# One transformer layer in fp32: the first feed-forward starts from a feature-major copy of x, with pair 0 in native fp32

**Profile.** How to read it: one execution, slowest core, us unless ns; L and a number is a source line. 1 busy time by engine, 2 the same in 40 slices (tenths; PEclk the granted TensorE clock), 3 DMA queues, 4 the chain that set the end, 5 groups by cost and what they waited for, 6 DMA issues and landing times.

```text
span 2350.2 us, 31176 instructions
## 1 busy us (share of the span) xinstructions
PE 2313.1 (98%) x10979; PEld 1931.1 (82%) x10979; DVE 1561.4 (66%) x1983; ACT 847.5 (36%) x1229; POOL 804.9 (34%) x557
## 2 busy tenths in 40 slices
PE   6999999999999999999999999999999999999998
PEld 5888888888878888888888887788888888888887
DVE  6766666577754785785696594742686666567677
ACT  5333333243564224324224322512343333333443
POOL 5554545200423213223223235223555454550002
PEclk9999999999999999999999999999999999999999
DMA  4333334466842122123122135444323333327576
GB/s 147 90 112 89 117 93 124 151 195 209 267 142 54 28 87 85 27 74 97 30 73 82 55 108 181 145 158 152 108 77 107 110 91 112 89 94 253 164 224 232
DMA packets 237765, 283.88 MB, mean 121 GB/s; under 512 B 11061, under 2 KB 164179, under 8 KB 234835
## 3 DMA queue, kind: packets, MB, share of 16 engines
q1 hardware_dynamic: 231123, 269.80, 36.6%
q10 hardware_dynamic: 6528, 12.58, 1.4%
HBM read 209.47 MB, written 72.88 MB: 120 GB/s over the span
## 4 chain that ended last, share of the span: by engine, by line
PE 67%; DVE 2%; DMA 1%; issue 1%; ACT 0%; POOL 0%; POOLq 0%; ACTq 0%; DVEq 0%; SPq 0%
PE PU L660 10%; PE PU L662 10%; PE PU L661 10%; PE PU L791 4%; PE PU L792 4%; PE PU L793 4%; PE PG L980 2%; PE PU L892 2%; PE PU L894 2%; PE PU L893 2%; PE PG L792 2%; PE PG L791 2%; PE PG L793 2%; PE PG L894 1%; PE PG L892 1%; PE PG L893 1%
## 5 line engine op out<-in xcount | busy, mean ns | idle before, releaser
L660 PE MATMUL PU<-XH,w_h 128*128 128x512 f32 x992 | 394.6, 398 | 5.6 <-POOL w_l L2321 3.5
L662 PE MATMUL PU<-XH,w_l 128*128 128x512 f32 x992 | 387.5, 391 | 0.0
L661 PE MATMUL PU<-XL,w_h 128*128 128x512 f32 x992 | 387.4, 391 | 0.0
L2326 POOL TENSOR_TENSOR ws<-pw,ws 128x512 fp32r<-128x512 f32 x176 | 251.6, 1432 | 214.7 <-ACT ws L1262 214.7
L2066 DVE SCALAR_TENSOR_TENSOR PG<-ub,cw,PG 128x512 f32<-128x512 f32 x464 | 308.1, 753 | 6.0 <-issue 6.0
L2321 POOL TENSOR_TENSOR w_l<-w_raw,w_h 128x2048 fp32r<-128x2048 f32 (+1 forms) x39 | 174.8, 4483 | 314.2 <-ACT w_h L1162 314.2
L660 PEld LDWEIGHTS PU<-XH,w_h 128*128 128x128 f32 x992 | 187.1, 189 | 48.2 <-POOL w_l L2321 7.0
L2326 POOL TENSOR_TENSOR ws<-s_sum,ws 128x512 fp32r<-128x512 f32 x126 | 165.6, 1323 | 178.3 <-ACT ws L1262 178.3
L662 PEld LDWEIGHTS PU<-XH,w_l 128*128 128x128 f32 x992 | 187.0, 188 | 39.7
L661 PEld LDWEIGHTS PU<-XL,w_h 128*128 128x128 f32 x992 | 187.1, 189 | 38.2 <-issue 0.5
L2376 POOL TENSOR_SCALAR st<-st 128x1 f32<-128x1 f32 (+1 forms) x48 | 19.9, 414 | 474.7 <-ACT junk L1195 194.8
(11 more groups left out here) (332 smaller groups left out, 5397.4 us busy)
## 6 DMA issues: line engine op xcount, KB each, us to landing
pw<-in_ffn_w_in SPq DMA_DIRECT2D x88, 512.0 KB, 5.8
f_raw<-f_d SPq DMA_DIRECT2D x154, 256.0 KB, 3.2
f_raw<-in_ffn_w_out SPq DMA_DIRECT2D x132, 256.0 KB, 4.0
w_raw<-in_w_mix_in SPq DMA_DIRECT2D x50, 512.0 KB, 4.7
f_d<-s_buf SPq DMA_DIRECT2D x22, 1024.0 KB, 5.0
f_d<-hid SPq DMA_DIRECT2D x22, 512.0 KB, 2.6
x_d<-FACC SPq DMA_DIRECT2D x16, 512.0 KB, 2.9
gate_d<-tmp ACTq DMA_DIRECT2D x16, 512.0 KB, 2.8
```

Of the source, the lines that this page charges most:

```text
L660: pe.matmul(dst, hi(k), xh(k), start=(n == 0), stop=False)
L661: pe.matmul(dst, hi(k), xl(k), start=False, stop=False)
L662: last = pe.matmul(dst, lo(k), xh(k), start=False, stop=(n == KT - 1))
L2326: PT(ws[:, i, 1, :, :], form_source(name, par), ws[:, i, 0, :, :], ALU.subtract).then_inc(form_lo, 1)
```

**Timings so far.**

| | us |
|---|---|
| time, median of 3 runs (lowest to highest) | 2352.23 (2350.86 to 2353.56) |
| profiled execution, span | 2350.2 |
| TensorE busy | 2313.1 (98%) |
| VectorE busy | 1561.4 (66%) |
| ScalarE busy | 847.5 (36%) |
| GpSimd busy | 804.9 (34%) |
| first matmul or transpose starts | 16.65 |
| first product of pair 2 starts | 77.34 |
| first product of pair 3 starts | 97.58 |

**Computes.**

```python
def rms_norm(x, g):
    y = x * lax.rsqrt(jnp.mean(x * x, axis=-1, keepdims=True) + EPS)
    return y * g

def swiglu_ffn(h, w_in, w_out):
    gate, up = jnp.split(h @ w_in, 2, axis=-1)
    return (jax.nn.silu(gate) * up) @ w_out

x = x + 0.5 * rms_norm(swiglu_ffn(rms_norm(x, ffn1_pre_g), ffn1_w_in, ffn1_w_out), ffn1_post_g)
x = x + rms_norm(token_mixer(rms_norm(x, mix_pre_g), ...), mix_post_g)
x = x + 0.5 * rms_norm(swiglu_ffn(rms_norm(x, ffn2_pre_g), ffn2_w_in, ffn2_w_out), ffn2_post_g)
```

**Modification.** The host hands x in a second time, laid out feature-major (`c_xt`, by half and by 128 features), and the gains, biases and conv taps already as columns. Pair 0 becomes four blocks of eight native fp32 matmuls on raw x, with the gain multiplied into pair 0's weights; the norm's row scale is built by squares, a sum over features (`x_mean`), a power and a spread over partitions (`x_spread`), and multiplied into pair 0's outputs. The feature-major x is then normalised in place (`xt_norm`), split into hi and lo, and subtracted in place into T1 to T4 by GpSimd (`xt_sum`). Pair 1 is computed without the scheme (`pair_block`, 24 matmuls a block). The first feed-forward has no transposes any more; the second keeps its front. The diff, cut to its core (TensorE, ScalarE, VectorE, GpSimd, then the loads and the host):

```diff
@@ TensorE @@
+            def raw_block(up, half, bank, halfway=None):
+
+                dst = BANK[bank][0]
+                for k in range(KT):
+                    if k == 4 and halfway:
+                        halfway(half)
+                    if up == 0:
+                        pe.wait_ge(w0_ready, 1 + k // 4)
+                        pe.wait_ge(xt_in[half][xt_part(half, k)], 16)
+                    elif k == 0:
+                        pe.wait_ge(w0_ready, 3)
+                    last = pe.matmul(dst, pw[:, 0, up, k, :], XT[:, k, half * HALF:(half + 1) * HALF],
+                                     start=(k == 0), stop=(k == KT - 1))
+                last.then_inc(p_done, 1)
+
...
+            def x_mean(half):
+
+                pe.wait_ge(xsq_sum, 7 * half + 7)
+                for c in range(4):
+                    last = pe.matmul(BANK["YW"[half]][1][:, c:c + 1], s_x[:, half, c * P:(c + 1) * P], ones_m[:, 0:1],
+                                     start=True, stop=True)
+                last.then_inc(x_var, 1)
+
+
+            def x_spread(half):
+
+                pe.wait_ge(x_diag, half + 1)
+                pe.matmul(BANK["YW"[half]][1], ones_m[:, :], diag_x[:, half, :], start=True, stop=True).then_inc(x_rows, 1)
+
+
+            def pair_block(up, half, bank):
+
+                if up:
+                    pe.wait_ge(hid_ready, half + 1)
+                dst = BANK[bank][1]
+                for part in range(2):
+                    form, slot = FRONT_W0[2 * up + part]
+                    xform = f"B{part + 1}{half + 1}"
+                    hi, lo = XF[xform]
+                    w = SLOTS.index(slot)
+                    pe.wait_ge(form_lo, forms_done(0, 1, form))
+                    for k in range(4):
+                        pe.wait_ge(x_lo, fills_of(0, xform) + k + 1)
+                        pe.matmul(dst, ws[:, w, 0, k, :], hi[:, k, :], start=(part + k == 0), stop=False)
+                        pe.matmul(dst, ws[:, w, 0, k, :], lo[:, k, :], start=False, stop=False)
+                        last = pe.matmul(dst, ws[:, w, 1, k, :], hi[:, k, :], start=False, stop=(part + k == 4))
+                last.then_inc(p_done, 1)
+
+            def first_phase():
+
+                pe.wait_ge(const_set, 3)
+                raw_block(0, 0, "X")
+                x_mean(0)
+                raw_block(1, 0, "Y", x_spread)
+                raw_block(0, 1, "Z")
+                x_mean(1)
+                raw_block(1, 1, "W", x_spread)
+                pair_block(0, 0, "X")
+                pair_block(1, 0, "Y")
+                pair_block(0, 1, "Z")
+                pair_block(1, 1, "W")
...
@@ ScalarE @@
+            def first_front():
+
+                act.wait_ge(cols_in, 16)
+                for half in range(2):
+                    for k in range(KT):
+                        x_square(half, k)
+                copy_row(0)
+                raw_gate(0)
+                form0(0)
+                xt_fill("B11")
+                form0(1)
+                xt_fill("B21")
+                form0(2), form0(3)
+                copy_row(1)
+                raw_gate(1)
+                xt_fill("B12")
+                xt_fill("B22")
+                pair_gate(0)
+                xt_fill("T1")
+                xt_fill("T3")
+                pair_gate(1)
+                form(0, "A11", 2, 0, None, products_done(0, 1, "G11"))
+                form(0, "S2", 2, 0)
+                xt_fill("T2")
+                form(0, "S1", 2, 0)
+                form(0, "A12", 2, 0, None, products_done(0, 1, "G11"))
+                xt_fill("T4")
+                form(0, "S3", 2, 0, None, products_done(0, 1, "U11"))
+                form(0, "S4", 2, 0)
+                form(0, "A22", 2, 0, None, products_done(0, 1, "U11"))
+                act.wait_ge(o_stored, 32)
@@ VectorE @@
+            def x_eps_add(half):
+
+                dve.wait_ge(x_var, half + 1)
+                TS(st[:, 8 * half:8 * half + 4], BANK["YW"[half]][1][:, 0:4], EPS, None, ALU.add).then_inc(x_eps, 1)
+
...
+            def x_diagonal(half):
+
+                dve.wait_ge(x_rstd, half + 1)
+                for c in range(4):
+                    last = TS(diag_x[:, half, c * P:(c + 1) * P], ident[:, :], st[:, 8 * half + 4 + c:8 * half + 5 + c],
+                              float(D), ALU.mult, ALU.mult)
+                last.then_inc(x_diag, 1)
+
...
+            def xt_norm(form, k):
+
+                half, k0 = XT_PLACE[form]
+                x = XT[:, k0 + k, half * HALF:(half + 1) * HALF]
+                STT(x, x, cols[:, V_FFN1 + k0 + k:V_FFN1 + k0 + k + 1], x_row[:, half, :], ALU.mult, ALU.mult)\
+                    .then_inc(x_norm, 1)
+
+            def xt_rest(form, k):
+
+                half, k0 = XT_PLACE[form]
+                dve.wait_ge(x_hi, 4 * XT_FILLS.index(form) + k + 1)
+                hi, lo = XF[form]
+                TT_(lo[:, k, :], XT[:, k0 + k, half * HALF:(half + 1) * HALF], hi[:, k, :], ALU.subtract).then_inc(x_lo, 1)
+
+            def xt_form(form):
+
+                half = XT_PLACE[form][0]
+                dve.wait_ge(p_done, products_done(0, 0, f"U0{half}"))
+                xt_norm(form, 0)
+                for k in range(1, 4):
+                    xt_norm(form, k)
+                    xt_rest(form, k - 1)
+                xt_rest(form, 3)
+
+            def raw_hidden(half):
+
+                dve.wait_ge((gated0, gated1)[half], 1)
+                buf = (sb1, u3)[half][:, 0, :]
+                TT_(buf, buf, x_row[:, half, :], ALU.mult).then_inc(g_half, 1)
+                dve.wait_ge(g_half, half + 1)
+                TT_(buf, BANK["YW"[half]][0], buf, ALU.mult).then_inc(hid_ready, 1)
+
...
+            def first_front():
+
+                dve.wait_ge(cols_in, 16)
+                dve.wait_ge(w0_in, 16)
+                w0_scale(0)
+                dve.wait_ge(gate_full[0], 16)
+                w0_scale(1)
+                for k in range(1, 6):
+                    xsq_add(0, k)
+                dve.wait_ge(up_full[0], 16)
+                w0_scale(2)
+                xsq_add(0, 6), xsq_add(0, 7)
+                x_eps_add(0)
+                for k in range(1, 4):
+                    xsq_add(1, k)
+                dve.wait_ge(ident_in, 16)
+                x_diagonal(0)
+                for k in range(4, 8):
+                    xsq_add(1, k)
+                g_scale(0)
+                xt_form("B11")
+                xt_form("B21")
+                raw_hidden(0)
+                x_eps_add(1)
+                x_diagonal(1)
+                g_scale(1)
+                xt_form("B12")
+                xt_form("B22")
+                raw_hidden(1)
+                sums(0, 2, 0, 1)
+                for k in range(4):
+                    xt_rest("T1", k)
+                pair_hidden(0)
+                for k in range(4):
+                    xt_rest("T3", k)
+                for k in range(4):
+                    xt_rest("T2", k)
+                pair_hidden(1)
+                for k in range(4):
+                    xt_rest("T4", k)
...
@@ GpSimd @@
+            def xt_sum(form):
+
+                dst, a, b, ready = {"T1": ("B11", "B12", "B11", "B12"), "T3": ("B12", "B22", "B12", "B22"),
+                                    "T2": ("B22", "B22", "B11", "B22"), "T4": ("B21", "B21", "B22", "B21")}[form]
+                for k in range(4):
+                    out, x, y = [XT[:, XT_PLACE[f][1] + k, XT_PLACE[f][0] * HALF:(XT_PLACE[f][0] + 1) * HALF]
+                                 for f in (dst, a, b)]
+                    pool.wait_ge(x_norm, fills_of(0, ready) + k + 1)
+                    pool.wait_ge(x_lo, fills_of(0, dst) + k + 1)
+                    if form == "T3":
+                        pool.wait_ge(x_t, k + 1)
+                    elif form != "T1":
+                        pool.wait_ge(x_t, 4 * XT_SUMS.index(form) + k - 3)
+                    PT(out, x, y, ALU.subtract).then_inc(x_t, 1)
+
+            def first_front():
+
+                x_pow(0)
+                form_rest(0, "A11", 1, 1), form_rest(0, "A12", 1, 1)
+                x_pow(1)
+                form_rest(0, "A21", 1, 1, "S3"), form_rest(0, "A22", 1, 1)
+                xt_sum("T1")
+                xt_sum("T3")
+                form_rest(0, "A11", 2, 0), form_rest(0, "S2", 2, 0)
+                xt_sum("T2")
+                form_rest(0, "S1", 2, 0), form_rest(0, "A12", 2, 0)
+                xt_sum("T4")
+                form_rest(0, "S3", 2, 0), form_rest(0, "S4", 2, 0), form_rest(0, "A22", 2, 0)
+
...
@@ loads @@
+            sp.dma_start(cols[:, 0:VROWS], cols_c).then_inc(cols_in, 16)
+            sp.dma_start(pw[:, 0, 0, 0:4, :], w1v[:, 0:4, 0:P]).then_inc(w0_in, 16)
+            load_xt(0, 0)
+            sp.dma_start(pw[:, 0, 0, 4:8, :], w1v[:, 4:8, 0:P]).then_inc(gate_full[0], 16)
+            load_xt(0, 1)
+            load_xt(0, 2)
+            load_xt(0, 3)
+            up_raw(0, w1v, 0)
+            load_xt(0, 4)
...
@@ host @@
```

(200 more changed lines are left out.)

307 lines of the change are left out of this document (144 added, 163 removed).

**Estimate beforehand.** TensorE (98% busy) bounds the kernel, VectorE and GpSimd its next stage: pair 0 ends near 44 us, 48 us of queue follow, P2 starts near 93, 7 us later than before, giving 2358 us, between 2345 and 2367.

**Effect.** The kernel now needs 0.72% more time.

The changed kernel takes 2368.66 us (median of 4 runs, 2367.95 to 2371.51), the kernel before 2352.02 us beside it: 1.0072 times the time, 95% interval 1.0058 to 1.0087. It is slower by 16.6 us; the profiled execution's span grew from 2350.2 to 2366.2 us.

A forecast was written before the change was run, and what follows sets the result against it.

The forecast's parts named there:

- The moment that counts is when pair 2's P2 starts: Front of the kernel: its worth is set by P2's start, 86.1 us before, forecast near 93, 7 us later.
- TensorE alone would gain well over 10 us: TensorE's front: dropping the 16.65 us until its start, 128 transposes and pair 1's scheme saves well over 10 us.
- Steps of 0.6 and 1.1 us in turn, 48 us of queue: From pair 0's end to the hidden sums: 41 VectorE and about 21 GpSimd steps taking turns, 24.6 + 23.1 = 48 us.
- Pair 0 ends near 44 us: TensorE's start near 6 us, native products 27.5, sums and spreads 3, load waits 2, U01's spread wait 5 us.
- All work behind P2 is the same: After pair 2's P2 starts: no change in the work was expected, so no time was added or saved there.
- The way to the other side: VectorE and GpSimd seldom meet: GpSimd at 1.27 us a step, P2 near 80, 2346 us; faster by over 0.2%: chance 0.26.

**Why the prediction was right in its direction and too small in its size.**

The kernel was forecast slower, with 2358 us and a range up to 2367; it takes 2368.66 against 2352.02 us, so the loss is 16.6 us where about 6 were forecast, and the time lies above the range. The main cause is the one that the prediction named: VectorE and GpSimd take turns on operands in SBUF, and P2 of pair 2 (pair 2 is the third of the hidden layer's 22 steps, P2 its product that may start only when ScalarE has copied P1 out of its bank) waits for the end of their queue, which runs for 51.2 us from VectorE's first norm of the second half of the tokens to the last of the first two pairs' hidden sums; VectorE's own 44 steps, at 0.6 us, are only 26 of these (an estimate). With GpSimd's 16 in-place subtractions moved to VectorE, which thereby had more to do, the queue took 44.0 us and the kernel 2361.3 us; with the norm's row scale read from PSUM, no other edit, 47.7 and 2363.6 us. The second cause, of about the same size, is the late start of that queue: with the second half's row scale computed earlier on VectorE the kernel took 2361.8 us. With both moves, subtractions and row scale, it took 2353.9 us, 1.0011 times the kernel before (1.0001 to 1.0020): together they take back 14.7 of the 16.6 us.

What made the forecast too small were the sizes of three terms: the end of pair 0 (5.5 us late), the number of steps in the queue (3.2 us), and the work behind P2, which was put at no change (2.4 us).

- *The moment that counts is when pair 2's P2 starts.* Right: 86.13 us before, 101.75 after, 15.6 us later, and ScalarE's copy of P1 had waited for the last hidden sum both times.
- *TensorE alone would gain well over 10 us.* Right in kind: the first matmul came at 5.56 us instead of 16.65, and pair 2's first product started at 75.49 us instead of 77.34 although TensorE had waited 9.2 us for VectorE in pairs 0 and 1. A native fp32 product of 128x512 took about 0.86 us as forecast, and leaving out 16 of the 32 (13.7 us) did not help: 2368.8 us.
- *Steps of 0.6 and 1.1 us in turn, 48 us of queue.* Right in kind, 3 us short: the queue took 51.2 us, from 49.50 to 100.72. The prices held and the count did not: 41 steps on VectorE and 21 on GpSimd were summed, the trace has 44 (three more with one operand in PSUM) and 23, and these make 51.7 us by the same prices. The Trainium skill ("SBUF — State Buffer", section "Who interferes with whom") says that a VectorE instruction with two SBUF inputs contends with a GpSimd instruction that reads SBUF, and one with at most one SBUF input, outside the 2-port modes, does not. The traces agree: the same norm took 1.77 us with its row scale in SBUF and 0.74 with it in PSUM, each time beside GpSimd's subtraction.
- *Pair 0 ends near 44 us.* This is the step that failed most: VectorE could begin the second half at 49.5 us. The first block of eight native matmuls, with the wait for its squares' sum, took 10.8 us (5.56 to 16.39) where eight matmuls take 6.9, so 3.9 us of waiting instead of 2, for loads above all (ScalarE's squares waited until 14.1 us for the first half's last part of x). Pair 0's last block, the up block of the second half, waited 7.05 us for its spread (the matmul that lays the row scale over the partitions) instead of 5, because the four small VectorE steps in front of it, the diagonal, took 2.89 us beside GpSimd where they took 0.87 alone. Sums and spreads took 4.4 us instead of 3, with the second spread at half rate (1.87 us against 0.86).
- *All work behind P2 is the same.* Wrong by 2.4 us: P2 to the start of pair 3 took 13.88 us instead of 11.45 (12.6 to 13.3 in the five other runs). TensorE had been idle for 8.93 us before P2, and its matmuls then started 0.43 us apart instead of 0.227; the granted clock was 0.61 between 100 and 110 us, a mean of 1.2 and 2.4 GHz. No term was given for that.

Added up: 5.5 us from pair 0, 3.2 from the queue and 2.4 from the clock, on top of the 7 us forecast for P2, make 18.1; pair 3 started 18.05 us later. Some 2 us came back after it, so the span grew by 16.0 us. The way to the other side, VectorE and GpSimd seldom meeting, did not occur: GpSimd's subtractions in the queue took 1.7 us each, not 1.27.

One thing was left untried: the order on VectorE. The hidden sums stand behind the four remainders of T4, one of the forms of x (89.58 to 94.98 us), which they do not need, and TensorE uses T4 first at 112.91 us. With the sums in front, P2 could start up to 5 us sooner, an estimate that no run tests.

**What to carry to other kernels.**

When a change takes work from a busy engine, sum the helpers' steps over the new stretch, and sum them as one queue where VectorE has two operands in SBUF beside a working GpSimd: here one step of each together cost 1.7 us, so a subtraction on VectorE lengthened the queue by 0.61 us and one on GpSimd by about 1.1 (an estimate). Where the data may stay in PSUM, reading one operand there lets that step run beside GpSimd (5.1 us for one changed operand). And look at what stands in front of a short step that another engine waits for: four small steps that take 0.87 us together, placed behind a whole form's norms and remainders and beside GpSimd, cost TensorE 7 us.

**What the runs showed of the hardware.**

- Four VectorE steps of 128x128 with a single tile as input (a multiplication by a column, fp32, SBUF to SBUF) also meet GpSimd: 2.89 us beside two of its steps, 0.87 alone. GpSimd's two kept their pace (2.48 us), so here VectorE alone waited.
- A turn is cheaper than the two steps one after the other: 0.60 and 1.27 us alone make 1.87, but one of each together took 1.70, so about 0.17 us of the two ran side by side (an estimate). The Trainium skill ("SBUF — State Buffer", section "Who interferes with whom") calls the port pair that the two engines share an exclusive lock; the 1.70 us agree but for that overlap.
- TensorE's clock fell in the stretches where it was kept waiting and gave back part of what was saved: with half of the native matmuls left out the granted clock was 0.62 between 40 and 50 us, behind a wait of 12.26 us, and two native matmuls took 2.3 us (45.60 to 47.93) instead of 1.7. The Trainium skill ("TensorE: Matmul & The Clock Gate", section "What's actually happening") names two levels, 1.2 and 2.4 GHz; 512 columns at these are 0.427 and 0.213 us (an estimate from the Trainium skill's figures), and the starts here are 0.43 and 0.227 us apart.
